# RWKV output and merge of a transformer block as one engine block: two weight blocks fetched during the scan, x fetched first, branch products and row spreads moved into gaps of TensorE

## The diff under test

- The RWKV output and the merge become one engine block, with buffers that lie in memory which the scan has left.
- The first two wide blocks (the branch weights) are issued at the start of the scan. At the start of the new block come g_up, norm2_g, x, and then wide blocks 2 and 3. The keys follow wide block 5.
- The products of the mLSTM branch (k 4 to 7 of each half) go between those of the RWKV output; those of the RWKV branch follow `y_own` at once. The row of gate 1 is spread ahead of them, the other three rows after the w_out products, and each row is spread with both halves side by side in one bank.
- VectorE's merging is split by branch, and the scale of the second normalisation is multiplied in before the root is there.

```diff
+        @block.sync
+        def _(sp):
+            for k in range(WIDE_AHEAD):
+                sp.dma_start(b.wide[k][:], a["w_wide"][BRANCH_BLOCK + k]).then_inc(b.wide_in[k], 16)
 
...
-def phase_rwkv_output(nc, a, b):
...
+WIDE_AHEAD = 2
...
-def phase_merge(nc, a, b):
...
+def phase_output_merge(nc, a, b, in_h):
...
-        blocks = range(BRANCH_BLOCK, WIDE_BLOCKS)
-        ring, ring_in = b.wide_ring, b.wide_in
-        merged, other = sb("merged", [TO, D]), sb("merged_b", [TO, D])
...
+        all_ = 2 * PAIRS * TO
+        spare = b.GX[:].rearrange("p c t -> p (c t)")
+        g_up = spare[:, 0:D_RWKV]
+        sq = spare[:, D_RWKV:D_RWKV + all_].rearrange("p (z c t) -> p z c t", z=2, c=PAIRS)
+        bonus = spare[:, D_RWKV + all_:D_RWKV + all_ + PAIRS * TO].rearrange("p (c t) -> p c t", c=PAIRS)
+        gd = spare[:, 2 * D_RWKV + PAIRS * TO:2 * D_RWKV + (PAIRS + 1) * TO]
...
         bank = [ctx.enter_context(nc.psum_tensor(f"ps_mg{k}", [P, 512], F32)) for k in range(8)]
+        ps_a, ps_b, ps_out, ps_t = bank[0:2], bank[2:4], bank[4:6], bank[6:8]
+        ps_m, ps_v = bank[6][:], bank[7][:]
+        ps_bonus, ps_g = (bank[k][:, 0:PAIRS * TO].rearrange("p (c t) -> p c t", c=PAIRS) for k in (4, 5))
+        row_bank = {ROW_GATE1: bank[6], ROW_SCALE2: bank[0], ROW_SHIFT2: bank[1], ROW_GATE2: bank[3]}
...
         @block.sync
         def _(sp):
+            sp.dma_start(g_up, a["g_up"]).then_inc(vec_in, 16)
+            sp.dma_start(g2[:], a["norm2_g"]).then_inc(g2_in, 16)
+            sp.dma_start(b.x1[:], a["x_own"]).then_inc(x_in, 16)
+            for n in range(WIDE_AHEAD, RING):
+                sp.dma_start(b.wide[n][:], a["w_wide"][BRANCH_BLOCK + n]).then_inc(ring_in[n], 16)
             for n in range(RING, len(blocks)):
 
                 sp.wait_ge(used, n - RING + 1)
-                sp.dma_start(ring[:, n % RING], a["w_wide"][BRANCH_BLOCK + n]).then_inc(ring_in[n % RING], 16)
-                if n == RING:
-                    sp.dma_start(b.x1[:], a["x_own"]).then_inc(x_in, 16)
+                sp.dma_start(b.wide[n % RING][:], a["w_wide"][BRANCH_BLOCK + n]).then_inc(ring_in[n % RING], 16)
+                if n == RING + 1:
                     sp.dma_start(b.keys[:], a["keys"]).then_inc(keys_in, 16)
             sp.wait_ge(keys_in, 16)
 
         @block.gpsimd
         def _(g):
+
+            steps = [(b.keX[:, :, OWN * C:TX], b.keX[:, :, TX:], ALU.add), (bonus, k_own, ALU.mult),
+                     (bonus, b.own[:, 0:R_TILES], ALU.mult), (bonus, spread(0), ALU.mult)]
+            for n, (x, y, op) in enumerate(steps):
+                g.tensor_tensor(bonus, x, y, op).then_inc(bonus_in, 1)
+                g.wait_ge(bonus_in, n + 1)
+            mod = b.mod[:].rearrange("p (n k) s -> p n k s", k=KT)[:, :, :, 0]
+
+            g.tensor_scalar(cols_[:, ROW_GATE1], mod[:, 2], 0.5, None, ALU.mult).then_inc(cols_done, 1)
+            g.tensor_copy(cols_[:, ROW_SHIFT2], mod[:, 3]).then_inc(cols_done, 1)
+            g.tensor_copy(cols_[:, ROW_GATE2], mod[:, 5]).then_inc(cols_done, 1)
+            g.tensor_scalar(cols_[:, ROW_SCALE2], mod[:, 4], 1.0, None, ALU.add).then_inc(cols_done, 1)
             g.tensor_tensor(fold[:], b.ident[:, 0:TO], b.ident[:, TO:P], ALU.add).then_inc(folded, 1)
             for e in range(HALVES):
                 g.tensor_copy(twice[:, e], b.ident[0:TO, 0:TO]).then_inc(twice_done, 1)
+            g.wait_ge(g2_in, 16)
+            g.wait_ge(cols_done, 4)
...
                     e = k % HALVES
-                    mm = pe.matmul(out[e * TO:(e + 1) * TO, :], src[:, k], ring[:, n % RING, k],
+                    mm = pe.matmul(out[e * TO:(e + 1) * TO, :], src[:, k], b.wide[n % RING][:, k],
                                    start=(k < ks.start + HALVES), stop=(k >= ks.stop - HALVES))
                 return mm
...
+            def branch_of_mlstm(half):
+                arrived(half)
+                multiply(half, ps_b[half], b.y_own, range(UNIT_KS, KT)).then_inc(branch_b, 1)
+
+            def row(n):
+
+                for j in range(KT // 2):
+                    for e in range(HALVES):
+                        col = e * KT // 2 + j
+                        mm = pe.matmul(row_bank[n][e * TO:(e + 1) * TO, j * P:(j + 1) * P],
+                                       cols_[:, n, col:col + 1].to_broadcast([P, TO]), b.ident[:], start=True, stop=True)
+                mm.then_inc(row_mm, 1)
+
+            pe.matmul(ps_m, b.block_ones[:], rwo, start=True, stop=True).then_inc(mean_mm, 1)
+            branch_of_mlstm(0)
+            pe.wait_ge(squared, 1)
+            pe.matmul(ps_v, b.block_ones[:], sq_flat, start=True, stop=True).then_inc(var_mm, 1)
+            pe.wait_ge(bonus_in, 4)
+            pe.matmul(ps_bonus.rearrange("p c t -> p (c t)"), b.block_ones[:], bonus.rearrange("p c t -> p (c t)"),
+                      start=True, stop=True).then_inc(bonus_mm, 1)
+            pe.wait_ge(vec_in, 16)
+            pe.wait_ge(gd_done, 1)
+            for c in range(PAIRS):
+                mm = pe.matmul(ps_g[:, c], g_up[:, c * P:(c + 1) * P], gd, start=True, stop=True)
+            mm.then_inc(gate_mm, 1)
+            branch_of_mlstm(1)
+            pe.wait_ge(centred, 1)
+            pe.wait_ge(cols_done, 4)
+            row(ROW_GATE1)
+            pe.wait_ge(ya_done, 1)
             for half in range(2):
-                arrived(half)
-                multiply(half, ps_a[half], b.y_own, range(0, UNIT_KS)).then_inc(branch_mm, 1)
-                multiply(half, ps_b[half], b.y_own, range(UNIT_KS, KT)).then_inc(used, 1)
+                multiply(half, ps_a[half], b.y_own, range(0, UNIT_KS)).then_inc(used, 1)
+            pe.wait_ge(row_out, 2)
             for half in range(2):
                 pe.wait_ge(merged_done, half + 1)
                 turn_rows(ps_t[half], merged, half * HALF).then_inc(turned, 1)
-            pe.wait_ge(copied, 2)
             for half in range(2):
                 arrived(2 + half)
+                pe.wait_ge(copied, 2)
                 multiply(2 + half, ps_out[half], merged_t).then_inc(used, 1)
+            pe.wait_ge(cols_done, 5)
+            for n in (ROW_SCALE2, ROW_SHIFT2, ROW_GATE2):
+                row(n)
             for half in range(2):
                 pe.wait_ge(h2_done, half + 1)
                 turn_rows(ps_t[half], h2, half * HALF).then_inc(h2_turned, 1)
@@ -2375,6 +2342,8 @@
 
             for n in range(q_blocks):
                 arrived(4 + n)
+                if n in (0, 3):
+                    pe.wait_ge(row_out, 6 if n == 0 else 8)
                 multiply(4 + n, bank[n], h2_t).then_inc(used, 1)
                 if n == 1:
 
@@ -2389,20 +2358,38 @@
 
         @block.scalar
         def _(act):
+            def row_copy(n, after):
+                act.wait_ge(row_mm, after)
+                for e, cols in enumerate(halves):
+                    act.activation(b.row[n][:, cols], row_bank[n][e * TO:(e + 1) * TO, :], ACT.Copy).then_inc(row_out, 1)
+
+            act.activation(gd, b.own[:, R_TILES, :], ACT.Tanh, scale=0.5).then_inc(tanh_done, 1)
+            act.wait_ge(centred, 1)
+            act.activation(sq_flat, rwo, ACT.Square).then_inc(squared, 1)
+            act.wait_ge(branch_b, 1)
+            act.activation(upper_b[:, halves[0]], ps_b[0][TO:P, :], ACT.Copy).then_inc(upper_b_out, 1)
+            act.wait_ge(var_mm, 1)
+            act.activation(sq_flat, ps_v, ACT.Ln, bias=b.eps[:, 1:2], scale=1.0 / C).then_inc(out_rooted, 1)
+            act.wait_ge(out_rooted, 1)
+            act.activation(sq_flat, sq_flat, ACT.Exp, scale=-0.5).then_inc(out_rooted, 1)
+            act.wait_ge(branch_b, 2)
+            act.activation(upper_b[:, halves[1]], ps_b[1][TO:P, :], ACT.Copy).then_inc(upper_b_out, 1)
+            row_copy(ROW_GATE1, 1)
             for half, cols in enumerate(halves):
-                act.wait_ge(branch_mm, half + 1)
-                act.activation(upper_a[:, cols], ps_a[half][TO:P, :], ACT.Copy).then_inc(upper_out, 1)
                 act.wait_ge(used, half + 1)
-                act.activation(upper_b[:, cols], ps_b[half][TO:P, :], ACT.Copy).then_inc(upper_out, 1)
+                act.activation(upper_a[:, cols], ps_a[half][TO:P, :], ACT.Copy).then_inc(upper_a_out, 1)
             for half, cols in enumerate(halves):
                 act.wait_ge(used, 2 + half + 1)
 
                 act.wait_ge(merged_done, 2)
                 act.activation(upper_a[:, cols], ps_out[half][TO:P, :], ACT.Copy).then_inc(out_upper, 1)
+            row_copy(ROW_SCALE2, 2)
+            row_copy(ROW_SHIFT2, 3)
             act.wait_ge(x1_done, 1)
             act.activation(rs[:], sums[:, 0:1], ACT.Ln, bias=b.eps[0:TO, 0:1], scale=1.0 / D).then_inc(rooted, 1)
             act.wait_ge(rooted, 1)
             act.activation(rs[:], rs[:], ACT.Exp, scale=-0.5).then_inc(rooted, 1)
+            row_copy(ROW_GATE2, 4)
 
             def query_rows(n):
                 act.wait_ge(used, 4 + n + 1)
@@ -2427,38 +2414,62 @@
...
```

(103 more changed lines are left out.)

14 lines of the change are left out of this document (8 added, 6 removed).

## What the kernel has to compute

```python
# rwkv_branch, after the scan
mu = jnp.mean(out, axis=-1, keepdims=True)
var = jnp.mean((out - mu) ** 2, axis=-1, keepdims=True)
gn = (out - mu) * lax.rsqrt(var + GN_EPS) * ln_w + ln_b
bonus = jnp.sum(rh * kh * lp["rwkv_r_k"].reshape(RWKV_HEADS, RWKV_HEAD), axis=-1, keepdims=True) * vh
y = jnp.sum(gn + bonus, axis=2).reshape(B, T, D_RWKV)
g = jax.nn.sigmoid(gd) @ lp["rwkv_g_up"]
# y_a = y * g
...
# token_mixer
merged = jax.nn.sigmoid(gate_a) * (y_a @ lp["w_branch_a"]) + jax.nn.sigmoid(gate_b) * (y_b @ lp["w_branch_b"])
out_x = merged @ lp["w_out"]
...
# reference
x = x + gt1 * out_x
x = x + gt2 * peer_ffn(modulate(rmsnorm(x, norm2_g[i]), sh2, sc2), peer_wq[i], peer_keys[i], peer_u[i], peer_v[i])
...
# peer_ffn
q = (hb @ wq).reshape(PEER_BLOCK, PEER_HEADS, 2, KEY_DIM)
```

## Baseline

| what | value |
|---|---|
| median of 3 runs | 999.43 us (996.23 to 1014.99) |
| time of the profiled execution | 998.89 us |
| its span on the slowest core (core 5) | 997.1 us (cores: 977.1 to 997.1) |
| busy TensorE, VectorE, ScalarE, GpSimd | 712.1, 512.4, 259.3, 340.4 us |
| granted TensorE clock, mean | 0.821 |
| wide_ring transfers | 8 of 2048 KB, median 16.3 us from issue to landing |
| x_own transfer | 256 KB, issued at 697.65 us, 17.6 us to landing |
| 600 to 675 us (scan) | clock 0.70, DMA 2 GB/s |
| 675.5 to 681 us (RWKV output, first part) | clock 0.50, DMA 187 GB/s |
| 681 to 687 us | clock 0.50, DMA 330 GB/s |
| 687 to 693.5 us (row spreads) | clock 0.96, DMA 331 GB/s |
| 693.5 to 701 us (branch products) | clock 1.00, DMA 332 GB/s |
| 706 to 711, 711 to 716 us (w_out products) | clock 0.50, 0.95 |
| 727 to 732, 732 to 737 us (query products) | clock 0.51, 1.00 |
| 750 to 997 us | routing and experts |

### Its profile

The page is one execution under the profiler, slowest core; times in us unless marked ns, Lnnn a source line. Parts: engine busy times, 40 slices in busy tenths (PEclk is TensorE's granted clock), DMA queues, the critical chain, the costliest instruction groups (busy, mean ns, idle before and its releaser), DMA issues. The chain is left out here.

```text
span 997.1 us, 16530 instructions; the slowest of 8 cores (977.1 to 997.1 us)
## 1 busy us (share of the span) xinstructions
PE 712.1 (71%) x6710; PEld 434.4 (44%) x6710; DVE 512.4 (51%) x1060; ACT 259.3 (26%) x598; POOL 340.4 (34%) x365
## 2 busy tenths in 40 slices
PE   5869876685999874777877886758581275666575
PEld 2257665363464343766766675656131021111111
DVE  1395877515825687455554655411517943333343
ACT  0544231213213774222332323114210111101111
POOL 0113554200010047355432542211003578846630
PEclk9879999797988976778677768757786599989998
DMA  8954666336013500000000000007923899999990
GB/s 238 319 170 129 194 205 188 108 106 227 19 40 96 200 25 0 3 3 2 3 3 3 3 2 3 2 1 268 346 125 117 271 331 319 332 323 334 326 336 30
DMA packets 38314, 143.27 MB, mean 144 GB/s; under 512 B 6424, under 2 KB 7960, under 8 KB 35296
## 3 DMA queue, kind: packets, MB, share of 16 engines
q1 hardware_dynamic: 19808, 75.11, 23.0%
q0 software_dynamic: 18432, 67.12, 20.3%
HBM read 141.95 MB, written 0.26 MB: 143 GB/s over the span
## 5 line engine op out<-in xcount | busy, mean ns | idle before, releaser
L2695 PE MATMUL ps_y<-v_rows,weighted_token_of 128*64 128x512 f32 x256 | 130.7, 648 | 102.8 <-DMA v_rows<-in_v,slot_expert 57.0
L2650 DVE SCALAR_TENSOR_TENSOR u_rows<-u_rows,h_rows 128x1024 f32<-128x1024 f32 x64 | 78.0, 1228 | 105.5 <-DMA u_rows<-in_u,slot_expert 105.3
L2695 PEld LDWEIGHTS ps_y<-v_rows,weighted_token_of 128*64 128x64 f32 x256 | 33.3, 146 | 199.6 <-issue 147.6
L1125 POOL TENSOR_TENSOR lm<-lt,rwkv_masks 128x256 f32<-128x256 f32 x85 | 58.9, 728 | 145.9 <-ACT lt L1154 145.7
L2641 POOL DMA_INDIRECT u_rows<-in_u,slot_expert x64 | 68.4, 1069 | 98.4 <-DVE slot_expert L2583 68.1
L2641 POOL DMA_INDIRECT v_rows<-in_v,slot_expert x64 | 68.0, 1062 | 40.1 <-PE ps_y L2695 30.7
L632 DVE SCALAR_TENSOR_TENSOR vM<-vM,silu_x 128x1024 f32<-128x1024 f32 x32 | 53.3, 1682 | 28.7 <-DMA vM<-in_ada_rows 28.7
L1202 PE MATMUL ps_rs<-xd,td 64*64 64x64 f32 x1088 | 51.8, 241 | 19.0 <-issue 15.4
L1166 ACT ACTIVATE xd<-ps_rs 128x256 f32<-128x256 f32 x85 | 32.7, 384 | 106.0 <-PE ps_rs L1202 79.2
L1436 DVE TENSOR_TENSOR ti<-ti,ps_rs 128x256 f32<-128x256 f32 x68 | 27.8, 409 | 62.0 <-PE ps_rs L1202 61.9
L1202 PE MATMUL ps_rs<-ti,lm 64*64 64x64 f32 x1088 | 52.9, 249 | 6.5 <-ACT kt L1159 2.0
(11 more groups left out here) (482 smaller groups left out, 1473.5 us busy)
## 6 DMA issues: line engine op xcount, KB each, us to landing
vM<-in_ada_rows SPq DMA_DIRECT2D x32, 512.0 KB, 4.4
wide_ring<-in_w_wide SPq DMA_DIRECT2D x8, 2048.0 KB, 16.3
gate_w<-in_w_wide SPq DMA_DIRECT2D x10, 1024.0 KB, 5.7
win_ring<-in_w_rw SPq DMA_DIRECT2D x14, 512.0 KB, 5.5
fX<-in_ada_w SPq DMA_DIRECT2D x2, 2048.0 KB, 14.8
x_slots<-in_x_slots SPq DMA_DIRECT2D x1, 2048.0 KB, 17.5
h_f<-in_ada_w SPq DMA_DIRECT2D x1, 2048.0 KB, 24.4
ada_row<-in_ada_rows SPq DMA_DIRECT2D x4, 512.0 KB, 20.6
```

Of the source, the lines that this page charges most:

```text
L1125: level_s[g].mark(g_.tensor_tensor(lm[g][:, n], lt[g][:], mask(1 - lanes[g][i].z, M_OFF + n, [P, PAIRS, C]), ALU.mult))
L2650: v.scalar_tensor_tensor(out=u[:, s % RU], in0=u[:, s % RU], scalar=1.0, in1=b.h2_rows[:], op0=ALU.mult, op1=ALU.mult, accum_out=dots[:, s ...
L2695: mm = pe.matmul(ps_y[k][0:TO, :], lhs[:, s // GROUP % 2, s % GROUP], vv[:, s % RV, k * (D // 2):(k + 1) * (D // 2)], start=(s == 0), stop ...
```

## A guess before measuring

One chain of dependent work, not the transfers, was taken to bound the kernel where the change acts; merged rows 9 to 10 us, x some 2 and scaling about 1 gave 12 to 13 off 999.4: 987 us, range 979 to 996.

## Timing with the edit

Change in run time: -1.5%.

The change made the kernel faster: 982.12 us median of 4 runs (980.34 to 986.63) against 999.92 us (996.23 to 1014.99), a ratio of 0.9854 with a 95% interval of 0.9816 to 0.9891, so 10.9 to 18.4 us less. Timed again, it was 982.75 us and 0.9841 (0.9783 to 0.9900). Medians and ranges are of all executions; ratios, intervals and averages over executions leave out the slow ones, in most of which the cores of one die ran at a lower clock.

The account below looks back on a forecast made before the run.

Parts of the forecast that it names:

- the chain bounds the stage: Between scan and first gather: dependent work, not transfers, is the bound; GpSimd waits 68.1 us for the first expert numbers.
- Merged rows 9 to 10 us sooner: Between scan and merged rows: half the branch products done before y_own, merged rows near 694.5 to 696, 9 to 10 us earlier.
- y_own 0 to 2 us later: Ahead of the variance: the first mLSTM product takes 1.8 to 3.5 us in a 1.4 us gap, delaying y_own 0 to 2 us.
- The wait for x worth 2 us: At VectorE's wait for x until 715.3 us: with x there, the second half of w_out binds, saving some 2 us.
- The scale ahead of the root worth 1 us: At the second normalisation: scaling ahead of the root takes away two VectorE operations, about 1 us.
- The transfers don't take it back: In the output block: wide blocks 2 and 3 land before 695 us, query blocks by about 718, near their first use.
- The slower case: Scan and RWKV products: 4 MB fetched delay scan start or instruction supply, half clock costs 3.5 us; 1003 us; chance 0.03 (over 2% slower).

## Looking back

### Why the prediction was right, and where its account was thin

The prediction said 987 us, from 12 to 13 us less in the chain between the scan and the first gather, with all else the same. Measured were 982.1 us, and 982.8 us when timed again. On all eight cores that stage fell from a median of 85.8 us to 74.2 us in one trace of the changed kernel and 74.7 us in another. The main cause of the outcome is the work of TensorE between y_own and the merged rows: that stretch fell from 16.3 to 6.9 us, since the row spreads no longer stand ahead of the branch products and half of these products is done before y_own is there. Against it y_own came 1.8 us later. Two smaller terms add up: 1.9 us from the merged rows to the sum of squares, 1.3 us from there to the scores.

The stage's 11.5 us less, with 1.9 us lost in the scan, would give about 990 us. The measured 982 us lies below 987 and not above it by luck, as far as this account goes: the rest came from where the prediction had nothing, and what is known of it stands at the end of this section.

Point by point:

- The prediction said that the chain bounds the stage, since GpSimd waits 68.1 us for the expert numbers, "the whole stage". Right in substance: the first gather moved with the chain, and the ratio to the kernel before fell with the stage over the variants that have one (85.1 us at 0.9971, 85.0 at 0.9965, 81.1 at 0.9937, 78.2 at 0.9884, 74.2 at 0.9854). The 68.1 us are not the whole of the 86.8 us, though: GpSimd's last work of the stage ended 18.7 us into it.
- Merged rows 9 to 10 us sooner after the stage's start. On core 5, whose rows it used, 9.4 us (29.1 to 19.7). By the medians 7.6 us: on five of the eight cores the products had started 5.2 us after y_own and not 7.2 to 7.7 as on the others, so one core's rows overstated the term. Its mechanism was right.
- y_own 0 to 2 us later, as one mLSTM product is put ahead of the variance at the lower clock. Right: 1.8 us by the median, 2.0 on core 5, where that product took 3.68 us at a granted clock of 0.50.
- The wait for x worth 2 us, as x comes first. The size was right (1.9 us), the reason half right. With x put back behind wide block 4 the changed kernel lost nothing (stage 74.3 us): two blocks fetched in the scan had shortened the queue. In the kernel before, x issued first did give 2.6 us.
- The scale ahead of the root worth 1 us: the stretch from the sum of squares to the scores fell by 1.3 us. No run had the scale moved alone, so how much of it is the scale's isn't shown.
- "The transfers don't take it back." Right for the change as made, but the step hides that it rests on the fetch ahead. With the branch blocks issued at the stage's start, TensorE stood 9.3 us at the product ahead of the variance, and the stage was 85.0 us: under 1 us of the gain was left. And with the rows moved alone in the kernel before, the stage was 85.1 us too: the products fell to the lower clock (9.9 us against 7.1 on one core) and the wait for x swallowed the rest (12.7 us on one core). Rows moved and x first together gave 81.1 us.
- The slower case named was that the fetch delays the scan's start or its instruction supply and that the RWKV products run at the half clock. The second didn't happen: the mLSTM products and the first row kept TensorE busy ahead of y_own, and the RWKV products took 3.65 us on all eight cores, at a granted clock of 1.00 on core 5. The first did, a little, where the sum had nothing for it: the scan's median was 286.2, 285.8, 287.1 and 288.0 us in the four traces with the fetch, and 284.1 to 285.7 us in the six without it, 1.9 us more in the mean. The loss arises in one place. By the medians over the cores the scan's 31st GpSimd operation began 39.8 to 40.3 us into the scan in the six traces and 41.6 to 43.2 us in the four. Some 23 us into the scan, after both blocks had landed (12.2 to 16.0 us from their issue), TensorE stood 1.9 to 3.5 us at one and the same product, with nothing to wait for in the profile: on 22 of the 32 cores with the fetch and on 10 of the 48 without. Core 0 of the changed kernel, whose scan starts at 373.79:

```profile
397.34 0.45 PE L1207 MATMUL ps_rs<-xd,td 64*64 64x64 f32 x9 [2.15 <-issue]
```

On all 32 cores that stood, the second 16 KB packet that the instruction queue q8 moved in the scan started 20.4 us or more into it; on the 48 others it started at 19.5 us or earlier. That points at the instruction supply which the prediction named, but no run changed it, and 10 cores stood so without the fetch.

How the parts share the stage's 11.5 us: with the mLSTM products back behind y_own the stage was 78.2 us, so their place is worth 4 us. 2.6 of them are the clock: on seven cores the branch products then took 9.2 to 10.0 us (on core 0 at 0.50 for the first 4.8 us), and the merged rows came 12.1 to 13.0 us after y_own; on the one core where they ran at 1.00 they took 7.1 us and the merged rows came after 10.0 us. There the w_out products ran at 1.00 as well, and the stage was as short as in the changed kernel (73.6 us). The fetch ahead has no worth without these products ahead of y_own (78.4 us with both undone) and is needed with them. The other 7.6 us are the rows out of the way and side by side, x early enough, the scale ahead of the root and the two phases in one block. In the kernel before, the rows moved alone gave 0.7 us, x first alone 2.6, both together 4.7; the rest wasn't taken apart.

The clock in these traces goes the way the Trainium skill has it: "TensorE: Matmul & The Clock Gate", "What's actually happening", says that the lower clock is the default and that activity releases it. The trace agrees, with 0.50 in the first 5.7 us of the changed kernel's stage, which TensorE worked through without a pause, and 0.97 in the 7.2 us after. For x, the Trainium skill's "DMA: Bandwidth & Descriptors", "Queues, rings and completion order", says that descriptors are consumed in ring order on each DMA engine. The traces agree: on core 5 of the kernel before, the 256 KB took 17.6 us to land when issued behind the wide blocks, and 5.9 us with x first and the rows moved.

What stays open: the ratios (0.9854 and 0.9841) give 14.6 and 15.9 us, while the stage gives 11.5 and the scan takes 1.9 back. Part of the difference is in the metric. The median of the eight cores came down by 11.0 us (987.0 us in the mean of 17 executions, 976.0 in 7), near what stage and scan give; the slowest core, which is the time, stood 9.6 us above that median before and 4.8 us after. Why the slowest core came closer isn't shown. The gathers don't explain it: from the first gather to the end the kernel before has 236.1 us, the changed one 234.6 and 232.0, and the variants 232.3 to 234.7 with no order, those of the kernel before among them. How the fetch and the late instruction packet hang together isn't settled either.

### What to carry to other kernels

An engine's idle gap ahead of a late operand pays twice: work moved into it no longer follows the operand, and it keeps the clock up for what does. But such work stands in the engine's order ahead of the critical operations, so its own inputs must be there first, else their wait is paid in full (9.3 us on one core here). When one wait in a chain is removed, look for the next transfer in the queue before adding gains up: rows alone gave 0.7 us, x alone 2.6, both 4.7; and read a term from all cores, since one of them overstated it by 2 us. A transfer moved into a phase that issues none isn't free either: look at the same instructions of that phase with and without it, as a total of 285 us hides a stop of 2 us.

### What the runs showed of the hardware

- Row spreads of 64 output partitions, issued alternately to the two halves of one bank, took 1.04 us for 16 instructions and 2.80 us for 48 at the full clock; one half at a time, 48 took 5.40 us at the full clock in the kernel with the rows moved, and the 64 of the kernel before took 9.18 us, part of it at the lower clock.
- On core 5 of the changed kernel 4.5 us lie between the RWKV products (1.00) and the w_out products, with small products of 0.4 and 0.7 us in them, and the w_out products began at the lower clock again: 0.50 for their first 4.9 us, 0.93 for the next 4.9. It isn't always so: with the mLSTM products back behind y_own, 4.0 us lay between the same two groups on three cores, and the w_out products took 7.09 us there, as at the full clock; on the other five cores it was 4.2 us, and they took 9.5 to 9.7.
- A 4 MB fetch issued at the start of the scan, landed 12.2 to 16.0 us later, went with a scan that was 1.9 us longer, of 285. TensorE stood 1.9 to 3.5 us at the same product some 23 us into it on 22 of 32 cores, against 10 of 48 without the fetch, and the start of the second 16 KB instruction packet of the scan parts the cores that stood (20.4 us and later) from those that didn't (19.5 us and earlier).
